# Rotation by VectorE in the attention heads, and a root by logarithm and exponential in the recurrence heads

## What was changed

In the attention heads the rotated halves came from a product with a permutation matrix (`swap128`) on TensorE, for queries and keys each. Now VectorE reads the normed tile's other 64 partitions and multiplies by the sine itself, with the sign in the same instruction; queries and keys go together. TensorE's step 1 is empty, and the two semaphores around it are gone. In the recurrence heads ScalarE's square root and VectorE's reciprocal are replaced by ScalarE's logarithm and its exponential with the factor -0.5.

```diff
         def att_pe(pe, h, k):
             elif k == 1:
-                wait(pe, s("at_qn"), h + 1)
-                for j in range(2):
-                    m = nc.tensor.matmul(AB[:, j, :], mat("swap128"), wk(j), start=True, stop=True)
-                m.then_inc(s("at_swapped"), 1)
+                return
         def att_dve(dve, h, k):
                 nc.vector.scalar_tensor_tensor(wk(0), wk(0), col("qg"), wk(6), ALU.mult, ALU.mult)
-                nc.vector.scalar_tensor_tensor(wk(1), wk(1), col("kg"), wk(7), ALU.mult,
-                                               ALU.mult).then_inc(s("at_qn"), 1)
+                nc.vector.scalar_tensor_tensor(wk(1), wk(1), col("kg"), wk(7), ALU.mult, ALU.mult)
+                dve.drain()
             elif k == 1:
-                wait(dve, s("at_swapped"), h + 1)
-                for j in range(2):
-                    nc.vector.tensor_tensor(wk(6 + j), AB[:, j, :], SIN, ALU.mult)
-                    nc.vector.tensor_tensor(wk(j), wk(j), COS, ALU.mult)
+                low, high = slice(0, P // 2), slice(P // 2, P)
+                qk = lambda i, part: wk(i, 2)[part].rearrange("p (j n) -> p j n", j=2)
+                pair = lambda t, part: t[part].unsqueeze(1).to_broadcast([part.stop - part.start, 2, SEQ])
+                nc.vector.scalar_tensor_tensor(qk(6, low), qk(0, high), -1.0, pair(SIN, high), ALU.mult, ALU.mult)
+                nc.vector.tensor_tensor(qk(6, high), qk(0, low), pair(SIN, low), ALU.mult)
+                dve.drain()
+                nc.vector.tensor_tensor(qk(0, slice(0, P)), qk(0, slice(0, P)), pair(COS, slice(0, P)), ALU.mult)
                 dve.drain()
                 nc.vector.tensor_tensor(wk(4, 2), wk(0, 2), wk(6, 2), ALU.add).then_inc(s("at_roped"), 1)
         def hg_act(act, h, k):
             elif k == 4:
                 wait(act, hg("ms"), h + 1)
-                nc.scalar.activation(wk(12), AB[:, 0, :], ACT.Sqrt, bias=SC[:, 0:1]).then_inc(hg("sd"), 1)
+                nc.scalar.activation(wk(12), AB[:, 0, :], ACT.Ln, bias=SC[:, 0:1])
+                act.drain()
+                nc.scalar.activation(wk(12), wk(12), ACT.Exp, scale=-0.5).then_inc(hg("sd"), 1)
         def hg_dve(dve, h, k):
             elif k == 4:
                 wait(dve, hg("sd"), h + 1)
-                nc.vector.reciprocal(wk(12), wk(12))
-                dve.drain()
                 nc.vector.scalar_tensor_tensor(wk(10), wk(10), col("hg"), wk(12), ALU.mult, ALU.mult)
```

More of the change, by code:

```diff
@@ L204, in s @@
             return S[name]
-        for name in ("sq", "stat", "sd", "qn", "swapped", "roped", "scores", "masked", "expd", "probs", "pt_t",
+        for name in ("sq", "stat", "sd", "roped", "scores", "masked", "expd", "probs", "pt_t",
                      "pt_a", "pt_d", "pv", "gs"):
```

## The program it belongs to

```python
def rms_norm(t, g):
    y = tf * lax.rsqrt(jnp.mean(tf * tf, axis=-1, keepdims=True) + EPS)
    return (y * g.astype(jnp.float32)).astype(t.dtype)

def rope(t, pos):
    ...
    t1, t2 = tf[..., :half], tf[..., half:]          # half = 64
    return jnp.concatenate([t1 * cos - t2 * sin, t2 * cos + t1 * sin], axis=-1)

# first_block
q = rope(rms_norm(a_q.reshape(bsz, seq, A_HEADS, HEAD_DIM), q_norm_g[layer]), positions)
k = rope(rms_norm(a_k.reshape(bsz, seq, A_HEADS, HEAD_DIM), k_norm_g[layer]), positions)
...
o_a = dsa_sparse_attention(q, k, v, qi, ki, wi).reshape(bsz, seq, A_WIDTH) * jax.nn.silu(a_g)
...
o_r = hgrn2_recurrence(r_q, r_f, r_i, lb)
o_r = rms_norm(o_r, hgrn_norm_g[layer]).reshape(bsz, seq, B_WIDTH) * jax.nn.silu(r_g)
mix = jnp.concatenate([o_a, o_r], axis=-1) @ w_out[layer]
```

## The kernel as it stood

| | |
|---|---|
| three executions | 3834.82, 3836.20, 3844.33 us (median 3836.2) |
| the profiled execution | 3836.17 us, span 3834.5 us |
| granted TensorE clock, mean | 0.955 |
| TensorE matmul busy | 3507.2 us, 91% |
| VectorE busy | 1774.2 us, 46% |
| ScalarE busy | 1399.7 us, 37% |
| GpSimd busy | 364.6 us, 10% |

### Its profile

The page is one execution under the profiler, slowest core; times in us unless marked ns, Lnnn a source line. Parts: engine busy times, 40 slices in busy tenths (PEclk is TensorE's granted clock), DMA queues, the critical chain, the costliest instruction groups (busy, mean ns, idle before and its releaser), DMA issues.

```text
span 3834.5 us, 51471 instructions
## 1 busy us (share of the span) xinstructions
PE 3507.2 (91%) x21068; PEld 2729.5 (71%) x21068; DVE 1774.2 (46%) x2242; ACT 1399.7 (37%) x1625; POOL 364.6 (10%) x718
## 2 busy tenths in 40 slices
PE   8998899999998798999999987999999958888797
PEld 1476677777877587777777774888888846666584
DVE  3547645556666423333332336342424226776434
ACT  1322233243343212333322215241414137887323
POOL 0001121222121000000000000000000013333000
PEclk9998999999999799999999998999999979999798
DMA  8422122322222142222222222333333323332321
GB/s 303 174 77 74 66 96 90 98 99 87 90 94 85 61 161 103 77 77 77 88 90 85 99 89 81 119 118 114 120 120 131 109 68 76 73 78 59 107 96 66
DMA packets 178951, 381.37 MB, mean 99 GB/s; under 512 B 111728, under 2 KB 117104, under 8 KB 145008
## 3 DMA queue, kind: packets, MB, share of 16 engines
q1 hardware_dynamic: 164352, 326.73, 25.3%
q0 software_dynamic: 14448, 52.50, 4.1%
HBM read 342.49 MB, written 35.13 MB: 98 GB/s over the span
## 4 chain that ended last, share of the span: by engine, by line
PE 76%; DVE 9%; ACT 5%; DMA 3%; issue 3%; POOLq 2%; SPq 1%; DVEq 1%; ACTq 1%; POOL 0%
PE PJ L288 15%; PE PJ L290 15%; PE PJ L289 15%; PE AB L288 6%; PE AB L289 6%; PE AB L290 6%; PE AB L229 2%; DVE WL L313 1%; POOLq L1293 1%; POOLq L1290 1%; PE AB L917 1%; DVE XL L388 1%; DVE WK L853 1%; DMA WS<-solved_scratch 1%; DMA X<-blocks_scratch 1%
## 5 line engine op out<-in xcount | busy, mean ns | idle before, releaser
L288 PE MATMUL PJ<-XH,WH 128*128 128x512 f32 x2848 | 1138.6, 400 | 100.0 <-DVE XL L388 58.1
L290 PE MATMUL PJ<-XH,WL 128*128 128x512 f32 x2848 | 1119.1, 393 | 0.0
L289 PE MATMUL PJ<-XL,WH 128*128 128x512 f32 x2848 | 1118.9, 393 | 0.0
L313 DVE TENSOR_TENSOR WL<-RAW,WH 128x2048 fp32r<-128x2048 f32 (+2 forms) x240 | 552.9, 2305 | 729.7 <-ACT WH L308 724.7
L308 ACT ACTIVATE WH<-RAW 128x2048 fp32r<-128x2048 f32 (+2 forms) x240 | 453.0, 1889 | 917.1 <-PE PJ L290 633.8
L288 PEld LDWEIGHTS PJ<-XH,WH 128*128 128x128 f32 x2848 | 542.0, 190 | 224.7 <-issue 81.5
L289 PEld LDWEIGHTS PJ<-XL,WH 128*128 128x128 f32 x2848 | 542.1, 190 | 115.6 <-issue 5.0
L290 PEld LDWEIGHTS PJ<-XH,WL 128*128 128x128 f32 x2848 | 540.8, 190 | 115.1
L288 PE MATMUL AB<-XH,WH 128*128 128x512 f32 (+1 forms) x960 | 375.5, 391 | 25.3 <-DVE XL L388 22.4
L289 PE MATMUL AB<-XL,WH 128*128 128x512 f32 (+1 forms) x960 | 375.3, 391 | 0.0
L290 PE MATMUL AB<-XH,WL 128*128 128x512 f32 (+1 forms) x960 | 375.1, 391 | 0.0
(11 more groups left out here) (374 smaller groups left out, 3907.4 us busy)
## 6 DMA issues: line engine op xcount, KB each, us to landing
RAW<-w SPq DMA_DIRECT2D x232, 1024.0 KB, 4.8
WK<-ada SPq DMA_DIRECT2D x32, 1024.0 KB, 4.9
GATE<-gate POOLq DMA_DIRECT2D x64, 256.0 KB, 2.9
rkvg_scratch<-WK POOLq DMA_DIRECT2D x16, 1024.0 KB, 4.8
x_scratch<-X POOLq DMA_DIRECT2D x8, 1024.0 KB, 5.7
X<-rkvg_scratch SPq DMA_DIRECT2D x32, 256.0 KB, 3.4
RAW<-rkvg_scratch SPq DMA_DIRECT2D x32, 256.0 KB, 3.6
X<-xT SPq DMA_DIRECT2D x4, 1024.0 KB, 15.6
```

What stands on the lines that cost most here:

```text
L288: nc.tensor.matmul(bank[0:width, n, :], hi, xh, start=first, stop=False)
L289: nc.tensor.matmul(bank[0:width, n, :], hi, xl, start=False, stop=False)
L290: m = nc.tensor.matmul(bank[0:width, n, :], lo, xh, start=False, stop=last)
L313: nc.vector.tensor_tensor(WL[k % 2][:, :, 0:w], narrow(RAW[k % 2], w), WH[k % 2][:, :, 0:w].bitcast(F32), ALU.subtract).then_inc(wl_ready, 1)
```

## Measured

Change in run time: -0.23%.

The changed kernel takes 3832.18 us (median of 20 executions) against 3840.13 us for the kernel before (20 executions, taken together with them; the three of the first table had a median of 3836.2). One of the changed kernel's executions was a slow one, with 5946.63 us at a mean granted clock of 0.552, and is left out of the ratio. The ratio is 0.9977, with a 95% interval of 0.9968 to 0.9986. That is 8.8 us less, between 5.4 and 12.3, where 13.4 were forecast; the two medians as they stand differ by 8.0 us. The profiled execution took 3827.32 us, with a span of 3824.7 us and a mean granted clock of 0.957.

The account below looks back on a forecast made before the run. TensorE was taken to set the time where the change acts. From 3836.2 us, 12.0 for the swap products and 1.4 at the last recurrence head were subtracted, giving 3822.8; predicted 3823 us, from 3817 to 3831.

Parts of the forecast that it names:

- The price of the product on TensorE: Attention heads: without the swap product, seven of eight heads each save 1.72 us on TensorE, 12.0 us in all.
- Nothing on TensorE takes their place: Attention heads: nothing fills the time of the removed swap products on TensorE, so the full 12.0 us go.
- The rotation on VectorE stays hidden: Attention heads: three products at 1.23 us replace four at 0.69; the added microsecond hides in VectorE's 7.10 us idle time.
- Logarithm and exponential: Recurrence heads: 1.98 us of table load and exponential replace a 3.35 us reciprocal; 1.4 us gained once, at the last head.
- the chain from the norm to the gated product: Recurrence heads: 1.4 us shorter, worth nothing inside the loop, where ScalarE waits for it (2.18 us) and TensorE does not.
- The feared cost of ScalarE's extra work: Recurrence heads: 2 us more ScalarE work per head makes TensorE wait seven times, 14 us come back, kernel takes 3840 us.

## Afterwards

### Why the prediction was partly right: the split of slot 2 had been hidden behind the product that went away

**The main cause.** A projection is done in four slots, 0 to 3, each a quarter of the input channels, and VectorE's split of a slot makes the low part of its weights. The change takes a 1.72 us product (queries and keys times the swap matrix) out of TensorE's order between slots 1 and 2 of the next projection, in seven attention heads that are bound by TensorE. The traces show that the spacing of the heads fell by only 0.63 us, from 55.23 to 54.60. TensorE now waits about 0.82 us in each of them for the low part of slot 2's weights, and with a slower restart of its matmuls it loses 1.09 us of the 1.72. VectorE makes that part in 2.29 us, but only behind a reciprocal of 6.55 us and two multiplications of 0.75 us. With this one split moved ahead of the two multiplications, and nothing else changed, the waits were gone, the spacing was 53.47 us, and the kernel took 3820.79 us, 0.41% less than the kernel before (interval 0.27% to 0.56%), where the change as it stands is 0.23% faster (0.14% to 0.32%). By the traces that reordering gives 7 x (54.60 - 53.47) = 7.9 us.

**The price of the product on TensorE: right.** It was forecast that leaving the swap product out shortens each of seven heads by 1.72 us. With the wait out of the way the runs show 1.76 us. The first head, which runs while VectorE chooses keys, gains nothing, as forecast: from its mean product to that of the next head it took 70.9 us before and 70.8 us in the changed kernel.

**"Nothing on TensorE takes their place": wrong, and this is the step that failed.** No work took the product's place, but a wait did. The forecast looked at what VectorE does behind the split of slot 2, where it had 7.10 us to spare, and not at the split itself. The trace before held the answer. The split ended at 472.43 us, the matmuls before the product were issued until 471.76 us, and the product covered the 0.67 us between. So at most 1.72 - 0.67 = 1.05 us could be gained, even before the drain that the change adds ahead of that split. Moving the drain behind the split took the wait from 0.82 to 0.56 us, so it is the smaller part of it, and 0.89 us in a head were then gained (55.23 - 54.34). Measured for the change as it stands were 0.63 us in a head, 4.4 us in all instead of 12.0.

**The rotation on VectorE stays hidden: right for its products, not for its drain.** Its three new products took 1.22 us each (forecast 1.23), and the idle time behind them went from 7.10 to 6.16 us. The drain that the rotation needs between it and the norm multiplications stands ahead of slot 2's split; the forecast put it at nothing, and it makes 0.26 us of the wait in each head. With the rotation changed alone, the kernel was 0.15% faster (interval 0.07% to 0.24%).

**Logarithm and exponential: right at the last head.** From the root, or the logarithm, to the multiplication behind it the last head took 4.15 us and takes 2.70, 1.45 us less, and the whole stretch of the last head got 1.2 us shorter (45.59 to 44.37); forecast were 1.4. With this half of the change alone the stretch was 44.24 us, and the ratio 0.9994 (0.9983 to 1.0005), too small to show in the executions. In the seven recurrence heads ahead of it TensorE is not seen to wait for any of this, as forecast: its waits there are the same two as before (11.8 and 8.2 us in all, now 11.9 and 8.2). The first of them, at the start of a head's products, was 15.0 us with this half of the change alone and 10.3 us with the rotation alone, so a small cost in these heads isn't excluded. 

In those seven heads the forecast also had the chain from the norm to the gated product 1.4 us shorter, and that is wrong there. In the first of them it took 4.89 us from the start of the root to the end of the multiplication behind the reciprocal (L855) before, and takes 4.83 us from the start of the logarithm (884.87) to the same end now. Before, that multiplication took 0.75 us, at most 0.92. Now it comes just behind the moment at which GpSimd issues a transfer and then multiplies a gate tile, and it took 2.13 or 2.14 us in six of the seven heads and 1.59 us in one; in the last head, where GpSimd does nothing beside it, it took 0.75. With the logarithm and exponential alone, and again with the drain moved, it took 0.75 us in the one loop head where it started ahead of GpSimd's issue (by 0.08 and 0.02 us), and 2.13 or 2.14 us where it started 0.07 or 0.08 us behind it. So the slow multiplication goes with this meeting in time; no run took GpSimd's work away. It cost nothing because TensorE does not wait for that chain in those heads. The lines of the first head, before and then changed (POOL is GpSimd):

```profile
888.63 0.69 ACT L819 ACTIVATE WK<-AB,SC 128x512 f32<-128x512 f32 x1
892.77 0.75 DVE WK L855
...
887.49 0.58 POOL L530 DMA_DIRECT2D GATE<-gate  x1 [0.67 <-POOL TBL L540]
887.56 2.14 DVE WK L855
890.89 0.63 ACT L712 ACTIVATE WK<-WK 128x512 f32<-128x512 f32 x1
```

The feared cost of ScalarE's extra work, 14 us in seven heads, did not come. ScalarE's first instruction for the next head (L712) had been waiting for VectorE's chain, 2.18 us in that head, and the second load and the exponential fill this wait: it started 6.09 us behind the root (at 894.72) and starts 6.02 us behind the logarithm now.

The forecast took the loads of ScalarE's function tables at 1.28 us each from the trace. The Trainium skill, "ScalarE: Activation LUTs", section "What ACT_TABLE_LOAD costs", has about 1283 ns for a load, and the trace agrees: 1.28 us. That section adds a drain of about 1380 ns to every switch to a different set. Here it is not to be seen: the load of the logarithm starts 0.02 us behind the instruction before it, and the logarithm 0.02 us behind the load.

```profile
940.53 0.59 ACT L816 ACTIVATE WK<-AB 128x512 f32<-128x512 f32 x1
941.14 1.28 ACT L819 ACT_TABLE_LOAD   x1
942.44 0.69 ACT L819 ACTIVATE WK<-AB,SC 128x512 f32<-128x512 f32 x1
943.18 1.28 ACT L821 ACT_TABLE_LOAD   x1
944.47 0.63 ACT L821 ACTIVATE WK<-WK 128x512 f32<-128x512 f32 x1
```

The section "Table sets: the hidden batching unit" of the same page has logarithm and exponential in one set, one load for both. This kernel, as built, has a load ahead of each of them, so the measurement decides: two loads.

**The sum.** By the traces the change gives 4.4 us in the attention heads and 1.2 us at the last head, 5.6 us; the executions give 8.8 us (5.4 to 12.3). The 5.6 us lie inside that interval, near its lower end, and which stage the 3 us between come from, if from any, is open. Between six traces (before, changed, four variants) the untouched rest of the kernel alone varied from 2518.8 to 2530.4 us. Of the 9 us between the forecast 3823 and the measured 3832.18 about 4 are not the change's: the forecast started from 3836.2 us for the kernel before, which took 3840.13 us in the set with the changed kernel. With the split moved, the same sum is 12.3 + 1.1 = 13.4 us, which is what had been forecast for the change, and the executions give 15.7 us (10.4 to 21.5).

### What to carry to other kernels

Before a piece of work is taken out of the engine that sets the time, look at what becomes ready while it runs. For the next instruction of that engine, find the end of each operand in the trace and compare it with the time at which the shortened engine will ask for it; the gain ends at the latest of them. An engine with half its time idle can still deliver late, if the one thing asked for stands behind a long instruction in its order, and then it can pay to move that thing forward without making anything shorter: here that gave 1.13 us in a head.

### What the runs showed of the hardware

VectorE's products over 64 partitions and 1024 columns took 1.22 us, as long as those over 128 partitions and 1024 columns (1.22 and 1.23 us). Half the partitions saved nothing here, so swapping the halves in two instructions cost 2.44 us where one instruction over all partitions takes 1.22.

In this trace an instruction whose input or output starts at another partition than that of the one before did not overlap with it. The rotation's first product started at 473.37, behind the end of the split at 473.34, and its second at 474.61, behind the end of the first at 474.59. The norm multiplications, which stay on the same partitions, overlapped by 0.08 us (469.46 plus 0.75, next at 470.13). The Trainium skill, "VectorE: DVE Perf Modes", section "Two Vector instructions with no wait between them", says that an instruction whose input or output starts in another quadrant (a group of 32 partitions) than the last one's is held until every earlier one has finished; the trace agrees, and by the 0.08 us of overlap and the 0.02 us of gap it costs about 0.1 us in each of the two places.

VectorE's reciprocal took 6.55 us for 1024 columns and 3.35 us for 512, 6.4 to 6.5 ns a column, against 1.23 us for a sum of 1024 columns. The wait that the change uncovered stands behind this instruction. What a shorter reciprocal would give was not tried; only the order was.
